# Routing of a mixture of experts: products that nobody reads in TensorE's waits, places counted on token rows, the tile of 16 rows stored first

## The diff under test

- PE issues products of the identity with a table (`steady`) into bank 4, which nobody reads: four after the logits, two and one (and one) between the turns of the second half of the rows, four ahead of the wait for `selected`, two ahead of the wait for the masked places.
- The places are counted on token rows: for each tile the products of all tiles up to it with the choice as the moving operand of 64 columns. DVE adds one and masks in place, PE turns the result back, the maximum is taken from the bank, and ACT copies it to `pg`. The places no longer wait for the gates; gates are spread later, in products of their own.
- The tile of 16 rows is turned, copied and stored first.
- POOL multiplies first and clears `xg` once the mean is subtracted. DVE selects units 0 and 1 while the deviation is awaited, writes the order before the two scatters, and raises the places of experts of high rank last, in two steps.

```diff
@@ -1457,16 +1457,18 @@
         bank = mem["bank"]
-        sums, sqs, lg_ps, bias_ps, sc_ps, rank_ps, both_ps = (bank[b] for b in (4, 5, 6, 7, 0, 5, 3))
+        sums, sqs, lg_ps, bias_ps, sc_ps, place_ps, row_places_ps, both_ps = (bank[b] for b in (4, 5, 6, 7, 0, 5, 4, 3))
         row_ps = [bank[b] for b in (1, 2, 3, 7, 1, 2)]
...
         sq, mean, rstd = mem["acc"][:, :, 0:W], sb("mean", [P, W]), sb("rstd", [P, W])
+        turn_order = tuple(range(2, NT)) + (0, 1)
         rows = rows_of(mem["acc"], 2)
...
         wr, rb, after = (mem[n] for n in ("router_w", "router_b", "after"))
+        steady = after.rearrange("p a t -> p (a t)")[:, 0:2 * P]
         wg = sb("wg", [P, DC, E]) if layer == DEPTH - 1 else view(mem["gate_up_5"], 0, DC, E)
@@ -1476,7 +1478,7 @@
         t8, ws = sb("t8", [P, NT, 8]), sb("ws", [P, NT])
-        maskT = sb("maskT", [E, W])
+        lifted = sb("lifted", [E, W])
         cm, key, rank, extra = (sb(n, [E, 1]) for n in ("cm", "key", "rank", "extra"))
@@ -1490,8 +1492,8 @@
         score_turned, rows_t, rows_c, stored = sem("scores_turned"), sem("rows_turned"), sem("rows_copied"), mem["rows_stored"]
-        step_s, selected, gated, ranked, masked, placed = (sem(n) for n in (
-            "step", "selected", "gated", "ranked", "mask_in", "placed"))
+        step_s, selected, gated, ranked, located, placed, gates_spread, counted = (sem(n) for n in (
+            "step", "selected", "gated", "ranked", "places_by_token", "placed", "gates_spread", "counted"))
         keyed, spread, placed_by, sorted_, maxed = (sem(n) for n in (
@@ -1510,12 +1512,14 @@
             def _(pool):
-                pool.memset(ex["xg"][:], 0.0).then_inc(ex["xg_zero"], 1)
                 pool.wait_ge(loaded, 48 * (layer + 1))
...
                     [P, DC, E]), ALU.mult).then_inc(weighed, 1)
-                for tt, (t0, n) in enumerate(tiles):
-                    pool.wait_ge(rows_c, NT + tt + 1)
+                pool.wait_ge(centred, DC)
+                pool.memset(ex["xg"][:], 0.0).then_inc(ex["xg_zero"], 1)
+                for i, tt in enumerate(turn_order):
+                    t0, n = tiles[tt]
+                    pool.wait_ge(rows_c, NT + i + 1)
                     pool.dma_start(mem["rows_dram"][t0:t0 + n, :], row_tile(tt)[0:n]).then_inc(stored, 16)
@@ -1537,13 +1541,19 @@
+                def stay_busy(n):
...
+                    for _ in range(n):
+                        pe.matmul(bank[4][:, 0:2 * P], ident[:], steady, start=True, stop=True)
...
+                stay_busy(4)
                 pe.wait_ge(scored, 1)
...
                 def turn_rows(i):
-                    half, tt = divmod(i, NT)
+                    half, tt = i // NT, turn_order[i % NT]
                     t0, n = tiles[tt]
@@ -1555,29 +1565,43 @@
                 for i in range(2 * NT):
+                    if i >= NT:
+                        stay_busy(2 if i == NT else 1)
                     turn_rows(i)
+                stay_busy(4)
                 pe.wait_ge(selected, 1)
                 for tt, (t0, n) in enumerate(tiles):
-                    mm = pe.matmul(rank_ps[0:E, 0:W], sel[0:n, tt, :], after[0:n, tt, 0:W],
-                                   start=(tt == 0), stop=(tt == NT - 1))
+                    for src, (_, held) in enumerate(tiles[:tt + 1]):
+                        mm = pe.matmul(place_ps[0:n, tt * E:(tt + 1) * E], after[0:held, src, t0:t0 + n], sel[0:held, src, :],
+                                       start=(src == 0), stop=(src == tt))
+                mm.then_inc(ranked, 1)
+                stay_busy(2)
+                pe.wait_ge(located, 1)
+                for tt, (t0, n) in enumerate(tiles):
+                    mm = pe.transpose(row_places_ps[0:E, t0:t0 + n], sel[0:n, tt, :], ident[0:n, 0:n])
                 mm.then_inc(ranked, 1)
...
                 mm.then_inc(ranked, 1)
-                pe.wait_ge(placed, 2)
-                pe.wait_ge(rows_c, 2 * NT)
-                for i in range(2):
-                    spread_unit(pe, mem, ex, i, spread_ps[i], W)
                 pe.wait_ge(mem["expert_consts"], 16 * len(EXPERT_CONSTS))
...
                 pe.matmul(key_ps[0:E, 0:E], ones[0:E, 0:E], keys[:], start=True, stop=True).then_inc(spread, 1)
-                pe.wait_ge(masked, 1)
+                pe.wait_ge(placed, 1)
+                pe.wait_ge(rows_c, 2 * NT)
+                pe.wait_ge(ex["unit_selected"], 2)
+                for i in range(2):
+                    pe.matmul(spread_ps[i][0][:, 0:W], ex["selw"][0:E, i], pg[0:E, 0:W], start=True, stop=True).then_inc(
+                        ex["rows_broadcast"], 1)
+                pe.wait_ge(placed, 2)
                 pe.wait_ge(placed_by, 2)
...
                 pe.matmul(sort_ps[0:1, E:2 * E], cm[:], at_rank[:], start=True, stop=True).then_inc(sorted_, 1)
+                for i in range(2):
+                    pe.matmul(spread_ps[i][1][:, 0:W], ex["selw"][E:, i], pg[E:, 0:W], start=True, stop=True).then_inc(
+                        gates_spread, 1)
                 pe.wait_ge(gu_ready, 32 * (layer + 1))
@@ -1603,18 +1627,20 @@
                 for i in range(2 * NT):
-                    half, tt = divmod(i, NT)
+                    half, tt = i // NT, turn_order[i % NT]
                     n = tiles[tt][1]
...
                     act.copy(dst, src).then_inc(rows_c, 1)
-                act.wait_ge(ranked, 2)
-                act.copy(maskT[:], both_ps[0:E, 0:W]).then_inc(masked, 1)
+                act.wait_ge(counted, 1)
+                act.copy(pg[0:E, 0:W], row_places_ps[0:E, 0:W]).then_inc(placed, 1)
+                act.wait_ge(ranked, 3)
                 act.copy(pg[E:, 0:W], both_ps[E:, 0:W]).then_inc(placed, 1)
                 for i in range(2):
-                    gates_in(act, ex, i, spread_ps[i], W)
+                    act.wait_ge(gates_spread, i + 1)
+                    act.copy(ex["gsb"][:, i], spread_ps[i][1][:, 0:W]).then_inc(ex["gates_in"], 1)
                 for m in range(min(ahead, FC)):
@@ -1631,6 +1657,10 @@
+                dve.wait_ge(mem["expert_consts"], 16 * len(EXPERT_CONSTS))
+                fixed = mem["unit_first"]
+                for i in range(2):
+                    select_unit(dve, mem, ex, i, fixed[:, len(UNITS) + i:len(UNITS) + i + 1])
                 dve.wait_ge(biased, 1)
@@ -1677,32 +1707,25 @@
                 link(dve.tensor_reduce(ws[:], gt, AX_X, ALU.add))
+                dve.wait_ge(ranked, 1)
+                dve.scalar_tensor_tensor(out=sel, in0=place_ps[:, 0:NT * E].rearrange("p (t e) -> p t e", t=NT), scalar=1.0,
+                                         in1=sel, op0=ALU.add, op1=ALU.mult).then_inc(located, 1)
                 link(dve.reciprocal(ws[:], ws[:]))
...
                 dve.tensor_tensor(gt, gt, ws[:].unsqueeze(2).broadcast_to([P, NT, E]), ALU.mult).then_inc(gated, 1)
-                dve.wait_ge(mem["expert_consts"], 16 * len(EXPERT_CONSTS))
-                fixed = mem["unit_first"]
-                for i in range(2):
-                    select_unit(dve, mem, ex, i, fixed[:, len(UNITS) + i:len(UNITS) + i + 1])
-                dve.wait_ge(masked, 1)
-
-                dve.scalar_tensor_tensor(out=pg[0:E, 0:W], in0=rank_ps[0:E, 0:W], scalar=1.0, in1=maskT[:],
-                                         op0=ALU.add, op1=ALU.mult).then_inc(placed, 1)
-                dve.wait_ge(placed, 2)
-                link(dve.tensor_reduce(cm[:], pg[0:E, 0:W], AX_X, ALU.max))
+                dve.wait_ge(ranked, 2)
+                dve.tensor_reduce(cm[:], row_places_ps[0:E, 0:W], AX_X, ALU.max).then_inc(counted, 1)
+                dve.wait_ge(counted, 1)
                 link(dve.scalar_tensor_tensor(out=key[:], in0=cm[:], scalar=float(E), in1=key_off, op0=ALU.mult,
...
                 dve.tensor_scalar(keys[:], ident[0:E, 0:E], key[:, 0:1], None, ALU.mult).then_inc(keyed, 1)
-                locate_unit(dve, mem, ex, 0, spread_ps[0], W)
                 dve.wait_ge(spread, 1)
...
                 dve.tensor_scalar(at_rank[:], ranks, rank[:, 0:1], None, ALU.is_equal).then_inc(placed_by, 1)
-                locate_unit(dve, mem, ex, 1, spread_ps[1], W)
                 for i in range(2):
-                    scatter_unit(dve, mem, ex, i, spread_ps[i], W)
-                link(dve.tensor_scalar(extra[:], rank[:], PAIR_RANKS - 0.5, float(SLOTS // 2), ALU.is_gt, ALU.mult))
+                    locate_unit(dve, mem, ex, i, spread_ps[i], W)
                 dve.wait_ge(sorted_, 1)
@@ -1710,9 +1733,12 @@
                 dve.tensor_copy(mem["count"][:], rank2[0:1]).then_inc(maxed, 1)
-                dve.wait_ge(ex["rows_broadcast"], 2)
-                link(dve.scalar_tensor_tensor(out=pg[0:E, 0:W], in0=maskT[:], scalar=extra[:, 0:1], in1=pg[0:E, 0:W],
-                                              op0=ALU.mult, op1=ALU.add))
+                dve.wait_ge(placed_by, 2)
```

(5 more changed lines are left out.)

## What the kernel has to compute

```python
scores = sigmoid(h @ w_router)                     # 64 experts
biased = scores + router_bias
grouped = biased.reshape(.., 8, 8)                 # 8 groups of 8 experts
group_score = sum(top_k(grouped, 2)[0], -1)        # keep the best 4 groups
_, idx = top_k(where(expert_mask, biased, -inf), 8)
w = take_along_axis(scores, idx, -1)
w = 2.5 * w / sum(w, -1, keepdims=True)            # gates of 8 experts a token
act = silu(h @ w_gate[e]) * (h @ w_up[e])          # 64 experts, width 256
routed = sum_e (act * gates[.., e]) @ w_down[e]
```

## The kernel as it stood

| what | value |
|---|---|
| three runs | 1558.3, 1550.01, 1551.57 us (median 1551.57) |
| profiled execution | 1548.17 us, its span 1546.3 us |
| mean granted TensorE clock | 0.968 |
| PE, DVE, ACT, POOL busy | 93%, 42%, 22%, 16% of the span |
| HBM read | 508.85 MB |
| routing, layer 0 and layer 1 | about 384 to 412 us and 1024 to 1053 us |

### Its profile

How to read it: one execution, slowest core, us unless ns; L and a number is a source line. 1 busy time by engine, 2 the same in 40 slices (tenths; PEclk the granted TensorE clock), 3 DMA queues, 4 the chain that set the end, 5 groups by cost and what they waited for, 6 DMA issues and landing times. The chain is left out here.

```text
span 1546.3 us, 24294 instructions
## 1 busy us (share of the span) xinstructions
PE 1439.7 (93%) x9414; PEld 849.9 (55%) x9414; DVE 649.5 (42%) x1461; ACT 342.0 (22%) x712; POOL 244.7 (16%) x323
## 2 busy tenths in 40 slices
PE   8999989999899999897999889989999989979996
PEld 6888768887445545353545467864543333424442
DVE  2767448632632433242433358053234323414324
ACT  3756454220410111010111030141101111101111
POOL 5779625200100000000000000011000000000000
PEclk9999999899999999998999989999999999989998
DMA  8669461049599999999999973498999999999994
GB/s 282 218 190 243 174 173 47 2 164 365 208 417 422 423 420 424 424 421 425 421 425 421 409 281 129 169 392 336 417 424 423 421 425 422 425 421 424 422 423 183
DMA packets 105679, 512.37 MB, mean 331 GB/s; under 512 B 36932, under 2 KB 42116, under 8 KB 68444
## 3 DMA queue, kind: packets, MB, share of 16 engines
q1 hardware_dynamic: 95740, 481.75, 78.7%
q0 software_dynamic: 9824, 29.05, 5.0%
HBM read 508.85 MB, written 17.10 MB: 340 GB/s over the span
## 5 line engine op out<-in xcount | busy, mean ns | idle before, releaser
L1855 PE MATMUL banks<-upper,e_xgT 128*64 128x512 f32 (+1 forms) x880 | 195.1, 609 | 3.5 <-DMA upper<-in_moe_gate_up 2.1
L2064 DVE TENSOR_TENSOR e_ac<-e_sl,banks 128x256 f32<-128x256 f32 x54 | 22.8, 421 | 405.8 <-ACT e_sl L1982 405.8
L346 PE MATMUL banks<-hT,dense_ring 128*128 128x272 f32 x768 | 183.3, 396 | 5.3 <-DMA dense_ring<-in_w_in 5.2
L1444 POOL DMA_INDIRECT x_xg<-rows_dram,x_idx x54 | 53.8, 996 | 824.7 <-DVE x_idx L1436 808.6
L346 PEld LDWEIGHTS banks<-hT,dense_ring 128*128 128x128 f32 x768 | 145.8, 191 | 39.0 <-DMA dense_ring<-in_w_in 5.4
L1855 PE MATMUL banks<-dense_ring,e_xgT 128*64 128x512 f32 (+1 forms) x288 | 134.5, 622 | 34.7 <-issue 34.7
L1855 PE MATMUL banks<-experts,e_xgT 128*64 128x512 f32 (+1 forms) x720 | 159.3, 604 | 1.1 <-DMA experts<-in_moe_gate_up 0.9
L1982 ACT ACTIVATE e_sl<-banks 128x256 f32<-128x256 f32 x54 | 20.8, 385 | 491.2 <-PE banks L1855 491.2
L1855 PEld LDWEIGHTS banks<-upper,e_xgT 128*64 128x64 f32 (+1 forms) x880 | 65.0, 131 | 91.0 <-issue 91.0
L1875 PE MATMUL banks<-x_sg,route_consts 128*128 128x272 f32 x432 | 104.4, 393 | 0.5 <-DVE acc L2051 0.5
L1873 PE MATMUL banks<-route_consts,x_sg 128*128 128x512 f32 x216 | 97.6, 594 | 0.8 <-DVE acc L2048 0.8
(11 more groups left out here) (450 smaller groups left out, 2061.1 us busy)
## 6 DMA issues: line engine op xcount, KB each, us to landing
upper<-in_moe_gate_up SPq DMA_DIRECT2D x45, 2048.0 KB, 27.9
experts<-in_moe_gate_up SPq DMA_DIRECT2D x36, 2048.0 KB, 27.1
upper<-in_moe_down SPq DMA_DIRECT2D x43, 1024.0 KB, 25.5
experts<-in_moe_down SPq DMA_DIRECT2D x43, 1024.0 KB, 26.4
dense_ring<-in_moe_down SPq DMA_DIRECT2D x38, 1024.0 KB, 25.5
dense_ring<-in_moe_gate_up SPq DMA_DIRECT2D x18, 2048.0 KB, 19.1
dense_ring<-in_w_in SPq DMA_DIRECT2D x47, 512.0 KB, 4.8
upper<-in_moe_gate_up SPq DMA_DIRECT2D x20, 1024.0 KB, 15.0
```

Source lines behind the costliest of these rows:

```text
L346: mm = pe.matmul(ps[g % 4][:, 0:T], slot[:, n % SLOTS_IN, c, :], hT[:, c, :], start=(c == 0), stop=(c == DC - 1))
L1444: pool.indirect_dma_start(out=ex["xg"][:, i % 2, :], out_offset=None, in_=mem["rows_dram"], in_offset=bass.IndirectOffsetOnAxis(ap=ex["idx ...
L1855: mm = pe.matmul(gub[e * n:(e + 1) * n, :], xgT[:, i % 2, c, e * n:(e + 1) * n], gate_up_weights(mem, j)[:, c, :], start=(c == 0), stop=(c ...
L2064: dve.tensor_tensor(ac[:], sl[:], gub[:, FF:], ALU.mult).then_inc(mul, 1)
```

## Expected

Bound by a fixed-size weight transfer stream in each expert stage. Layer 0 +2.2 and layer 1 -1.2 made +1.0: 1549.2 us profiled, plus 3.4 to the runs' median, 1552.6; range 1547.5 to 1557.5.

## Timing with the edit

The kernel needs nearly the same time, 0.32% more.

The changed kernel took 1557.51 us (median of 18 runs) against 1551.38 for the kernel before; the ratio is 1.0032, 95% interval 1.0019 to 1.0046. It is slower, by 5 us by the ratio and by 6.1 by the medians, where 1 us was forecast. One execution, the one profiled first, ran at a mean granted clock of 0.555 and took 2487 us; the ratio leaves it out (the other 17 have a median of 1557.5), and the profile after is that of e1, the same kernel run again: 1553.1 us of span (before 1546.3).

The account below looks back on a forecast made before the run.

Parts of the forecast that it names:

- +2.2 forecast: Layer 0's weight stream moves later by the larger of 1.4 and 2.6 - 0.4: +2.2 us, ends +0.5 and +3.5.
- -1.2 forecast: Layer 1's stream gets shorter as PE's half ends 2.0 sooner and closes a hole: -1.2 us, ends -2.0 and 0.
- the long subtraction at the front: Sign in DVE's mean subtraction: a 1.28 us L1628 is the first or second of its eight.
- the late places: Sign on PE: the place products start later than `selected`; worked for layer 0 as PE late by 0.6 us.
- the share: Sign in the weight stream: no DMA share below 0.9 about 10 us after SP's first issue.
- SP's trigger: SP's first expert issue comes 1.28 us after the gather or 0.83 after the order, whichever ends later.
- The gather lands by then.: Layer 0, end of PE's shared half: the gather is in by 413.3 us, so it adds no wait.
- The stall of the multiply: POOL's multiply, now first, stalls an early subtraction by 0.85 us: +0.8 in layer 0, +0.7 in layer 1.
- The fillers' price in layer 0: Layer 0 on PE: fillers of 0.459 us each, 12 before the places, make PE late by 0.6 us.
- the faster rival: The stall doesn't move forward and DVE paces layer 0: layer 0 +0.5, layer 1 -2.0, 1549 us; chance 0.18.
- Layer 1's clock: Layer 1 routing: 13 fillers hold the granted clock at 1.00 through 1023 to 1053, shared half 3.8 us.
- The two selections moved into DVE's wait: The two `select_unit` on DVE, 0.48 us in all, run in its wait for the deviation and cost nothing.

Follow-up runs that it names:

- e5: The changed kernel with DVE writing the order after the count, about 0.9 us later: 1551.49 us, ratio 0.9988 to the kernel before.
- e7: The kernel before, with POOL's first gather also waiting until the order is written: 1564.38 us, ratio 1.0066.
- e2: The changed kernel without any of its unread filler products on PE: 1556.86 us, ratio 1.0026 to the kernel before.
- e8: The kernel before with only POOL's order changed, router multiply first and memset after the mean is subtracted: 1555.32 us, ratio 1.0011.
- e4: The kernel before plus only the fillers that stand ahead of the choice: 1549.48 us, ratio 0.9974.
- e11: e4 run again, on another chip: 1545.94 us, ratio 0.9968 to the kernel before.
- e6: The changed kernel with the order written later, as in e5, and POOL's memset first as before: 1549.26 us, ratio 0.9992 to the kernel before.
- e3: The changed kernel with POOL's order of before, memset first and then the router multiply: 1554.45 us, ratio 1.0010 to the kernel before.
- e12: e6 run again, on another chip: 1548.41 us, ratio 0.9983 to the kernel before.

## Looking back

### Why the prediction was right and where it was wrong

The forecast was no change by the 0.5% bound, 1552.6 in a range to 1557.5. The measured median lies at the range's upper edge, and 0.32% is within the 0.5% that the forecast took for what can be told, but more runs set it clear of zero. That the time still fell into the range is luck in part: the width was meant for scatter, and it took in a layer whose sign was wrong. Layer 0 came out near (+2.2 forecast, +2.7 in the trace), though SP's first issue moved by 2.6 and the half's end by 3.9 from the stage's start, 1.2 and 1.3 us more than worked. Layer 1 did not: -1.2 forecast, +5.0 in the trace. Of the signs named for being right, three came: the long subtraction at the front, the late places, and SP's first issue in layer 1 (0.3 us sooner from the stage's start). Three did not: the clock fell twice within 1023 to 1053, SP's issue in layer 0 moved by more than 2, and the share fell to 0.17.

- **SP's trigger.** The step "1.28 after the gather or 0.83 after the order, whichever ends later" was wrong. SP issued 1.13 us (layer 0) and 0.83 us (layer 1) after the end of the order's cast before, and the same in e1 (409.46 to 410.59, 1048.97 to 1049.80) and e5. The gather's signal was last only in e7, where the gather was held, and there SP issued 0.85 and 0.56 us after the gather's start. I had fitted two constants to two numbers. The wrong 1.28 also hid the next error: by it the gather could never lead by less than 1.28 us.
- **"The gather lands by then."** This is the step that failed. It was said of layer 0, and for layer 1 the sum has no term for the gather's landing at all: unit 0 follows the shared half as if the gather were in, as it had been before at 3.9 us after issue. I moved the order ahead of DVE's other work and counted only what that gained. The order's early write let the weights go 0.75 us behind the gather, and it landed 9.9 us after issue. e5 (one line) and e7 (one wait) show it from both sides, and the packets show how. The second gather of layer 0 in the kernel before, which landed after 9.9 us, was there to read.
- **The stall of the multiply.** The mechanism held: the first subtraction was blocked, and the sums of squares began 2.32 us after the mean instead of 1.43. Its size was off. Where the clock held (e2, layer 0) the logits start 6.19 us after the mean instead of 5.51: +0.7, as forecast. In e1 the clock was at 0.50 for some 3 us at the sums in both layers, and the logits start 7.87 and 7.34 after the mean against 5.51 and 5.40: +2.4 and +1.9. Whether the stall itself brings the lower clock is not settled: layer 1 shows a low stretch of 3 to 4 us at this place in all four traces with the multiply first, but also in four of nine with the memset first; layer 0 in one of four and in none of nine.
- **The fillers' price in layer 0.** PE was late for the choice, as worked: score turn to places 403.05 - 396.64 = 6.4 against 6.8. But the other side of the account was missing. I took "layer 0 kept 1.00" as a property of the kernel; it was one execution. Up to its first gather, e7's layer 0 is the same program, and its clock fell 17 us after the mean. Read in steps of half a microsecond over 30 us, seven of the eight routing stages without fillers traced here (before, e2, e7, e8) have 12 to 14.5 us at the lower level, and the stage of layer 0 in rows 8 is the one that has none. Of the eighteen with fillers none has over 8. This fits e4's and e11's gain of 0.26% and 0.32%, 4 and 5 us, which the faster rival had priced at 1 us or so.
- **Layer 1's clock.** It held from the score turn through the count, as forecast, but not through the end: in e1 it was 0.50 again in the shared half (5.14 us for the forecast 3.8), which also began 1.3 us later than worked. So PE's half ended 0.6 us later than before from the stage's start, where -2.0 was forecast, and the gain of 1.2 in layer 1 would have been missed without the late gather too: e5 shows 0.5 there.
- **The two selections moved into DVE's wait** were costed at 0.48 us in all and took 2.10 in e1. They ended at 389.32, still ahead of PE's sums (390.97), so in e1's layer 0 they hid. Beside the memset one of them took 1900 ns for 272:

```profile
L1386 DVE TENSOR_SCALAR x_selw<-route_consts x2: 272/1086/1900, 387.2 to 387.4; 128x128 f32<-128x128 f32 x2
...
L1654 DVE TENSOR_TENSOR hT<-hT,r_mean x16: 405/426/1328, 383.5 to 1028.9; 128x272 f32<-128x272 f32 x8, 128x256 f32<-128x256 f32 x8
```

With the memset ahead (e6) both selections of layer 0 take 274 ns. (A small slip in the prediction: eight products in 3.93 us are 0.49 each and not 0.485; nothing turns on it.) The Trainium skill (SBUF — State Buffer, "SBUF: two separate sides") lets any GpSimd operation block a DVE operation that works in a mode with two ports, and one with two SBUF inputs only if it reads SBUF. Both rows agree: the memset, which reads nothing, holds up the selection, and the multiply a subtraction, which has two inputs; beside the memset of the kernel before no subtraction was held up. That the selection works in a mode with two ports is taken from the wait and shown by no row.

What the parts are worth in the medians: order written late instead of early -6.3 us (e1 to e5), memset first -3.3 (e1 to e3) and nothing that shows beside the late order (e5 to e6), fillers -3.5 and -6.7 in the kernel before (e4, e11; -4 and -5 by the ratios) and no gain in the changed one (e2 is 0.9 below e1, within uncertainty). They do not simply add. Why the fillers don't pay beside the late gather is argued, not shown: PE has those microseconds to wait anyway.

### What to carry to other kernels

A value that releases a large transfer should not come sooner than the small transfer that the next stage waits for is well on its way: give that one its head start, even by delaying the release. Before trusting a clock row of one execution, look at several, and price a filler by both what it delays and what the lower level costs in the executions that have it.

### What the runs showed of the hardware

- A first gather of 512 KB issued 0.85 us or less ahead of 3 MB of weights landed 9.5 to 10.4 us after issue; issued 0.99 us ahead or more, 3.5 to 5.1. A second gather right behind the first still landed late with 1.05.
- While both are under way the two queues send packet for packet: 190 packets of the gathers with 0.42 MB beside 195 of the weights with 2.52 MB (e1, 1051 to 1059 us).
- A memset on POOL held up a DVE selection (128x128): 1900 ns instead of 272.
- The same stage of the same kernel shows the lower clock in one execution and not in another: e6 has 3 us of it in layer 1 and e12, the same kernel, none. The kernel before's own times (1546.86 to 1560.09 over all its runs) may well hold both; of it there is one trace, so this is not shown.
